# Prompt attention by pairs of heads, a staggered state-space layer, and the sample softmax in chunks

**Profile.** The page is one execution under the profiler, slowest core; times in us unless marked ns, Lnnn a source line. Parts: engine busy times, 40 slices in busy tenths (PEclk is TensorE's granted clock), DMA queues, the critical chain, the costliest instruction groups (busy, mean ns, idle before and its releaser), DMA issues.

```text
span 2526.9 us, 25527 instructions
## 1 busy us (share of the span) xinstructions
PE 1978.4 (78%) x8405; PEld 1131.3 (45%) x8406; DVE 911.3 (36%) x2218; ACT 682.6 (27%) x1036; POOL 212.9 (8%) x245
## 2 busy tenths in 40 slices
PE   3599994758975525998779869999962678999994
PEld 1355553536431113776446444444432344444443
DVE  2401228571628896543322330000026950000004
ACT  1301221103626633542210222122224131222222
POOL 0000000000130010003410000000020001000002
PEclk9699995557995556998889879999975778999996
DMA  6200001001147730005730078963241027678416
GB/s 229 110 0 4 5 5 29 5 10 20 34 132 271 270 126 1 1 1 200 249 125 0 2 268 288 363 224 138 83 143 52 5 93 275 223 262 322 157 50 222
DMA packets 150635, 315.66 MB, mean 125 GB/s; under 512 B 29693, under 2 KB 96761, under 8 KB 144393
## 3 DMA queue, kind: packets, MB, share of 16 engines
q1 hardware_dynamic: 114241, 186.04, 21.3%
q0 software_dynamic: 27088, 94.87, 10.9%
q10 hardware_dynamic: 9216, 33.56, 3.2%
HBM read 365.69 MB, written 48.58 MB: 164 GB/s over the span
## 4 chain that ended last, share of the span: by engine, by line
PE 46%; DVE 11%; DMA 3%; ACT 3%; issue 2%; POOL 1%; DVEq 0%; ACTq 0%; SPq 0%; POOLq 0%
PE ps L1973 18%; PE ps L1983 9%; PE ps L1712 5%; PE ps L1959 2%; PE ps L1628 2%; PE ps L1608 2%; DMA arena<-y_rows,slots 1%; PE ps L1919 1%; PE ps L1651 1%; DVE arena L2401 1%; PE ps L1618 1%; DVE arena L2078 1%; DVE arena L1403 1%; DVE hT L564 1%; PE ps L1672 1%
## 5 line engine op out<-in xcount | busy, mean ns | idle before, releaser
L1973 PE MATMUL ps<-arena,hT 128*128 x1024 | 454.5, 597 | 3.3 <-ACT hT L2030 3.3
L1973 PEld LDWEIGHTS ps<-arena,hT 128*128 128x128 f32 x1024 | 191.1, 192 | 221.4 <-issue 221.4
L1983 PE MATMUL ps<-arena,hT 128*128 x512 | 230.5, 593 | 2.3 <-ACT arena L2043 2.3
L2176 DVE TENSOR_TENSOR hT<-hT,ps 128x256 f32<-128x256 f32 x64 | 27.0, 421 | 465.7 <-ACT hT L2037 465.7
L437 PE MATMUL ps<-arena,hT 128*128 128x512 f32 (+5 forms) x576 | 171.2, 458 | 1.2 <-ACT arena L522 1.2
L1983 PEld LDWEIGHTS ps<-arena,hT 128*128 128x128 f32 x512 | 92.4, 190 | 95.5 <-issue 95.5
L2259 POOL DMA_INDIRECT hT<-h_rows,tok_of x64 | 60.1, 939 | 887.4 <-PE ps L1959 571.7
L437 PEld LDWEIGHTS ps<-arena,hT 128*128 128x128 f32 (+1 forms) x576 | 93.0, 182 | 74.3 <-issue 69.3
L2037 ACT ACTIVATE hT<-ps 128x256 f32<-128x256 f32 x64 | 24.6, 385 | 374.6 <-PE ps L1973 374.6
L1712 PE MATMUL ps<-hT,arena 128*128 128x352 f32 x384 | 115.9, 465 | 1.8 <-DVE hT L1848 1.8
L1386 ACT ACTIVATE arena<-arena,ints 128x768 f32<-128x768 f32 (+2 forms) x96 | 99.1, 1033 | 58.8 <-DVE ints L1433 46.6
(11 more groups left out here) (443 smaller groups left out, 2784.8 us busy)
## 6 DMA issues: line engine op xcount, KB each, us to landing
arena<-in_w_gate_dram SPq DMA_DIRECT2D x64, 1024.0 KB
arena<-in_w_up_dram SPq DMA_DIRECT2D x64, 1024.0 KB
arena<-in_w_down_dram SPq DMA_DIRECT2D x64, 1024.0 KB
arena<-in_w_ada_dram SPq DMA_DIRECT2D x40, 1024.0 KB, 5.0
y_rows<-arena ACTq DMA_DIRECT2D x64, 512.0 KB, 4.1
arena<-in_w_ada_dram SPq DMA_DIRECT2D x4, 2048.0 KB, 23.5
h_rows<-arena SPq DMA_DIRECT2D x16, 512.0 KB, 2.9
arena<-in_w_in_dram SPq DMA_DIRECT2D x1, 5408.0 KB, 29.9
```

Of the source, the lines that this page charges most:

```text
L1973: last = pe.matmul(ps[:, 2 + k % 2, :], v.xt[:, k % 2, d], v.w[:, bass.ds(slot + d * 512, 512)], start=(d == 0), stop=(d == DT - 1))
L1983: last = pe.matmul(ps[:, 5 + c, :], v.hidt[:, k % 2, f], v.w[:, bass.ds(slot + (4096 + f * D + c * 512), 512)], start=(f == 0), stop=(f == 1))
```

**Starting point.**

| what | value |
|---|---|
| median of 3 runs | 2531.02 us (2527.75 to 2531.57) |
| profiled execution, its own time | 2528.79 us |
| span of the profile | 2526.9 us |
| PE, DVE, ACT busy | 1978.4, 911.3, 682.6 us |
| mean granted PE clock | 0.848 |

**Task.**

```python
SEQ, DEC_BATCH, DEC_SEQ, PAST_LEN = 1024, 8, 4, 4096
SSM_GROUPS, SSM_GROUP, SSM_STATE = 32, 16, 64
N_HEADS, N_KV_HEADS, HEAD_DIM, TOPK_MAX = 8, 2, 64, 256

def s5_mixer(u, x0_re, x0_im, ...):
    abar_re, abar_im = mag * jnp.cos(li * dt), mag * jnp.sin(li * dt)
    bu_re = jnp.einsum('btgn,gpn->btgp', uf, bb_re)      # and bu_im
    _, _, xs_re, xs_im = lax.associative_scan(combine, (a_re, a_im, bu_re, bu_im), axis=1)
    y = (jnp.einsum('btgp,gnp->btgn', xs_re, c_re) - jnp.einsum('btgp,gnp->btgn', xs_im, c_im))
    y = y + d_skip * uf
    z = jax.nn.gelu(y)
    return z * jax.nn.sigmoid(z @ w_glu + b_glu), xs_re[:, -1], xs_im[:, -1]

def sparse_attend(q, k_sel, v_sel, valid):               # 4 query heads to each of 2 key heads
    s = jnp.einsum('btkgd,btnkd->btkgn', qg, k_sel) * hd ** -0.5
    s = jnp.where(valid[:, :, None, None, :], s, -jnp.inf)
    pr = jax.nn.softmax(s, axis=-1)
    return jnp.einsum('btkgn,btnkd->btkgd', pr, v_sel)
```

**Change tried.** There are three parts. (1) In the state-space layer `cap`, `ts` and `gs` exist twice, the inputs, rotations, output rows and response of quarter q+1 are formed around the scan of quarter q, and PE's products for `h` = 0 and 1 (rows 0 to 63 and 64 to 127) alternate. (2) Prompt attention takes two heads a step, one of each key head: scores from 64 rows each with no padded queries, and values with V as the stationary operand, each head into its own 64 rows. The result comes out turned, so it is divided by means of a broadcast of 1/sum by a product of ones with a diagonal. The scores of a pair take four banks and exist once. (3) In sample attention each chunk's copy also gives its maximum, and the exponential is cut into four quarters and a tail; ACT copies turned probabilities after the five.

```diff
@@ tensor_s5
+    def output(q, js):
+        pe.wait_ge(s["dve_sx"], q + 1)
+        pe.wait_ge(s["t_in"], 128 * (q + 1))
...
+        for j in js:
...
+            for h, rows in halves:
+                pe.matmul(big[h], v.ut[:, 8 * q + 2 * j + h], ts[:, 2 * j + h], start=True, stop=False)
+            for c in range(2):
+                for h, rows in halves:
+                    pe.matmul(big[h], v.sx[rows, c, j, 0:128], cap[rows, c, j, 1:9].rearrange("p t n -> p (t n)"),
+                              start=False, stop=(c == 1))
...
+    for q in range(NQ):
         if q + 1 < NQ:
             tensor_s5_output_rows(pe, m, s, v, q + 1)
+            turn_input(q + 1)
+            drive(q + 1)
+        output(q, (0, 1))
+        if q + 1 < NQ:
+            response(q + 1)
+        output(q, (2, 3))
@@ vector_s5
+    inputs(0)
+    rotations(0)
+    outputs(0)
+    responses(0)
+    for q in range(NQ):
...
         dve.wait_ge(s["pe_w"], q + 1)
         cmul(dve, ch, v.z[:, 0], v.z[:, 1], w[0], w[1], v.rt[:, 0], v.rt[:, 1], t4, conj=True)
...
+        if q + 1 < NQ:
+            inputs(q + 1)
...
+                ch.go(dve.tensor_tensor_scan(v.z[:, c, j], ...))
+        if q:
+            dve.wait_ge(s["pe_y"], q)
+        cmul(dve, ch, v.sx[:, 0, :, 1:129], v.sx[:, 1, :, 1:129], v.z[:, 0], v.z[:, 1], v.rt[:, 0], v.rt[:, 1], t4,
+             last=(s["dve_sx"], q + 1))
+        if q + 1 < NQ:
+            rotations(q + 1)
+            outputs(q + 1)
...
+        if q + 1 < NQ:
+            responses(q + 1)
@@ tensor_attend
+    def products(n):
+        i, g = n // 4, n % 4
+        if n:
+            pe.wait_ge(s["dve_s"], 2 * n)
+        for c in range(0, P * (i + 1), 512):
+            w = min(512, P * (i + 1) - c)
+            for hh in range(2):
+                rows = slice(64 * hh, 64 * hh + 64)
+                last = pe.matmul(ps[:, 2 * hh + c // 512, 0:w], m.allT[rows, Q_SLOT + g, i * P:(i + 1) * P],
+                                 m.allT[rows, K_SLOT, c:c + w], start=True, stop=True)
+        last.then_inc(s["pe_s"], 1)
...
+    def broadcast(i):
...
+        for hh in range(2):
+            last = pe.matmul(ps[64 * hh:64 * hh + 64, 6 + (i + 1) % 2, :], m.all_ones[:, 0:64],
+                             v.diag[:, 4 * hh:4 * hh + 4].rearrange("p g r -> p (g r)"), start=True, stop=True)
+    def values(n):
...
+        for k in range(i + 1):
+            for hh in range(2):
+                last = pe.matmul(ps[64 * hh:64 * hh + 64, 6 + i % 2, g * P:(g + 1) * P], m.v[:, k, 64 * hh:64 * hh + 64], v.pt[n % 2][:, hh, k],
+                                 start=(k == 0), stop=(k == i))
+    for n in range(PAIRS + 2):
+        if n < PAIRS:
+            products(n)
+        if 1 <= n <= PAIRS:
+            turn(n - 1, 0)
+        if n >= 2:
+            if n % 4 == 1:
+                broadcast(n // 4 - 1)
+            values(n - 2)
+        if 1 <= n <= PAIRS:
+            turn(n - 1, 1)
@@ vector_attend
+    for n in range(PAIRS + 3):
+        for hh in range(2):
+            if n < PAIRS:
...
+                dve.wait_ge(s["pe_s"], n + 1)
+                if n >= 2:
+                    dve.wait_ge(s["pe_pt"], 2 * (n - 2) + hh + 1)
+                ch(dve.tensor_tensor_reduce(v.p[n % 2][hh][:, 0:width], ps[:, 2 * hh:2 * hh + 2, :]..., mask_at(m, i), ...))
+                ch.mark(dve.tensor_scalar(v.nmx[:, k:k + 1], v.mx[:, k:k + 1], -SCALE, None, ALU.mult), s["dve_s"], 2 * n + hh + 1)
+            if 1 <= n <= PAIRS:
+                copy_turn(n - 1, hh)
+        if n % 4 == 0 and n:
...
+            ch.mark(dve.tensor_tensor(v.diag, m.ident..., v.rcp..., ALU.mult), s["dve_dg"], i + 1)
...
-            ch.mark(dve.tensor_copy(v.ps[:, 512 * c:512 * c + n], ps[:, ...]), s["dve_ss"], k + 1)
-        ch(dve.tensor_reduce(v.smx[:, 0:1], v.ps, AX, ALU.max))
+            ch.mark(dve.tensor_scalar(v.ps[:, 512 * c:512 * c + n], ps[:, ...], 1.0, None, ALU.mult, ALU.max,
+                                      accum_out=v.part_mx[:, c:c + 1]), s["dve_ss"], k + 1)
+        ch(dve.tensor_reduce(v.smx[:, 0:1], v.part_mx, AX, ALU.max))
@@ scalar_attend
-    pad_queries(act, ch, m, s, QPADS[0], Q_SLOT, 0, 6)
...
-        ch.mark(act.activation(v.ps, v.ps, ACT.Exp, bias=v.smx[:, 1:2], scale=SCALE, accum_out=v.srs[:, 0:1]), s["act_se"], half + 1)
+        for k, part in enumerate(score_parts(v)):
+            ch.mark(act.activation(part, part, ACT.Exp, bias=v.smx[:, 1:2], scale=SCALE, accum_out=v.part_sum[:, k:k + 1]), s["act_se"], 5 * half + k + 1)
```

More of the change, by code:

```diff
@@ L768, in tensor_s5, with turn_input @@
     last.then_inc(s["pe_steps"], 1)
-    for q in range(NQ):
-        if q == 0:
-            tensor_s5_output_rows(pe, m, s, v, 0)
+    def turn_input(q):
         pe.wait_ge(s["dve_bbp"], q + 1)
@@ L790, in tensor_s5 @@
                     g = 8 * q + 2 * j + h
-                    rows = slice(64 * h, 64 * h + 64)
[L792 to L796, removed]
+                    rows, at = slice(64 * h, 64 * h + 64), 32 * c + 8 * j
+                    last = pe.matmul(ps[rows, 7, at:at + 8], v.ws[:, c, j, rows], v.uts[:, g], start=True, stop=True)
@@ new lines, in drive, with response @@
+        last.then_inc(s["pe_w"], 1)
+    def response(q):
+        pe.wait_ge(s["dve_cap"], q + 1)
+        for j in range(4):
+            for c in range(2):
+                for h in range(2):
+                    rows = slice(64 * h, 64 * h + 64)
+                    last = pe.matmul(ps[0:GN, 3 + h, 128 * j:128 * j + 128], v.bb[rows, c, j],
+                                     v.cap[q % 2][rows, c, j, 0:8].rearrange("p t n -> p (t n)"), start=(c == 0), stop=(c == 1))
+        last.then_inc(s["pe_g"], 1)
@@ L805, in tensor_s5 @@
-        last.then_inc(s["pe_g"], 1)
+        cap, ts = v.cap[q % 2], v.ts[q % 2]
+        halves = [(h, slice(64 * h, 64 * h + 64)) for h in range(2)]
+        for j in js:
+            big = [ps[:, h, 128 * j:128 * j + 128] for h in range(2)]
+            small = [ps[32:32 + NB, 3 + h, 64 * j:64 * j + 64] for h in range(2)]
+            for h, rows in halves:
+                pe.matmul(big[h], v.ut[:, 8 * q + 2 * j + h], ts[:, 2 * j + h], start=True, stop=False)
+            for c in range(2):
+                for h, rows in halves:
+                    pe.matmul(big[h], v.sx[rows, c, j, 0:128], cap[rows, c, j, 1:9].rearrange("p t n -> p (t n)"),
+                              start=False, stop=(c == 1))
+            for h, rows in halves:
+                pe.matmul(small[h], v.uts[:, 8 * q + 2 * j + h], ts[:, 2 * j + h, 64:128], start=True, stop=False)
+            for c in range(2):
+                for h, rows in halves:
+                    last = pe.matmul(small[h], v.x0t[rows, c, 4 * q + j:128:16], cap[rows, c, j, 1:5].rearrange("p t n -> p (t n)"),
+                                     start=False, stop=(c == 1))
@@ L806, in tensor_s5 @@
+        if js[-1] == 3:
+            last.then_inc(s["pe_y"], 1)
+    tensor_s5_output_rows(pe, m, s, v, 0)
+    turn_input(0)
+    drive(0)
+    response(0)
+    for q in range(NQ):
         if q + 1 < NQ:
             tensor_s5_output_rows(pe, m, s, v, q + 1)
-        pe.wait_ge(s["dve_sx"], q + 1)
-        pe.wait_ge(s["t_in"], 128 * (q + 1))
[L811 to L824, removed]
@@ L1002, in vector_s5, with inputs @@
     t4 = [v.tmp[i][:, 0:512].rearrange("p (j e) -> p j e", j=4) for i in range(4)]
-    for q in range(NQ):
+    def inputs(q):
         js = slice(4 * q, 4 * q + 4)
@@ L1533, in attend_views, with half_turns @@
     return v
[L1536 to L1548, removed]
+PAIRS = 4 * (TT - 1)
+def half_turns():
+    at, turns = [0, 0], {}
+    for n in range(PAIRS):
+        blocks = n // 4 + 1
+        for hh in range(2):
+            parts = [(0, 0, 4), (1, 4, blocks - 4)] if blocks > 4 else [(hh, 0, blocks)]
+            turns[n, hh] = []
+            for bank, first, count in parts:
+                turns[n, hh].append((bank, first, count, at[bank]))
+                at[bank] += 1
+    return turns
+TURNS = half_turns()
 def turned(eng, s, half, c):
@@ L1585, in pool_attend, with score_parts @@
                                     bass.IndirectOffsetOnAxis(ap=m.rows_past[:, col:col + 1], axis=0)).then_inc(s[f"kv_in{n % 3}"], 16)
+def score_parts(v):
+    return [v.ps[:, 1024 * k:1024 * (k + 1)] for k in range(4)] + [v.ps[:, PAST:PAST + NT]]
 def chunk_of(v, n, b, g):
@@ L1595, in tensor_attend @@
     pe.wait_ge(s["dve_mask"], 7)
[L1596 to L1624, removed]
-            for g, first, blocks in turns(k_):
-                copied(pe, s, g)
-                for k in range(first, first + blocks):
-                    last = pe.matmul(ps[:, 6, h * HD:(h + 1) * HD], v.pt[:, k_ % 2, k], m.v[:, k, 64 * (h // 4):64 * (h // 4) + 64],
-                                     start=(k == 0), stop=(k == i))
-            last.then_inc(s["pe_pv"], 1)
-        if n >= 4 and (n - 4) % NH == NH - 1:
-            i = (n - 4) // NH
-            pe.wait_ge(s["dve_o"], i + 1)
```

(66 more changed lines are left out.)

212 lines of the change are left out of this document (95 added, 117 removed).

**Forecast.** The prediction took all three stages to lie one behind the other on the path that sets the end, so savings add up: 34 + 30 + 8 = 72 us, giving 2459 us, range 2425 to 2490.

**After the run.** Faster: a run takes 3.5% less time than it did.

The changed kernel takes 2442.21 us (2440.69 to 2444.82, 4 runs) against 2531.3 us of the kernel before: a ratio of 0.9651, 95% interval 0.9634 to 0.9668, or 89 us less. The forecast was 2459 us, 2425 to 2490.

A forecast was written before the change was run, and what follows sets the result against it.

The forecast's parts named there:

- Prompt attention, forecast 30 us: Prompt attention: 45 us off 188, less small blocks' lower gain and 1 to 2 us a block for diagonal and broadcast.
- a quarter off the 188 us stage: Prompt attention: two heads go from 8.3 us to a loop of about 6.2, which takes 45 us off.
- 15 us for small blocks and for the broadcast: Prompt attention: small blocks gain less, diagonal and broadcast cost 1 to 2 us a block, so 45 becomes 30 net.
- The loop over the single set of scores: Prompt attention: products, two maxima of some 1.5 us and a DVE copy stand in a loop of about 6.2 us.
- The reason given for the cheap scores: Prompt attention: a pair's scores go from 3.9 to 1.9 us if both halves of the array run together.
- The state-space layer, forecast 34 us: State-space layer: 24 us from three quarters at 8 each, and 10 us more in the last quarter.
- DVE alone would set the pace: State-space layer: with two copies DVE limits a quarter to about 38 us instead of 46.1.
- The mis-sized term of that sum: State-space layer: DVE's work in a quarter, put at about 34 us from 44.3 busy in 60.
- The step that failed: State-space layer: DVE waits 6.9 us until outputs let it write the next `cap`; two copies were to remove this.
- The 4 us of waiting for the response: State-space layer: with two copies, some 4 us of waiting for the response remain in DVE's 38 us quarter.
- Sample attention, forecast 8 us less: Sample softmax: maximum nearly vanishes, five exponentials cost 2 us more, transposes overlap, fewer final copies: 4 us a half.
- Slower through the clock: Prompt attention: PE gaps drop the clock from 1.00 to 0.53, 188 us become some 270, kernel about 2570; slower 0.04.

**Why the prediction was right in the whole and where its terms were off.**

The forecast was 72 us less, to 2459 us, in a range of 2425 to 2490; the change gave 89 us, 2442.21. That all three stages lie in line with the end was right: 87 us of the profile's difference is the sum of the stretches, and from the product with `w_out` on nothing changed (1224.9 and 1224.8 us). The total came closer than its terms, and that is in part luck: two stages gave 18 and 6 us more than forecast, the third 12 us less, and the mechanism of two of them was another.

**The main cause.** Prompt attention gave 48.1 us and the state-space layer 40.4. In prompt attention PE set the pace before and after. Its busy time in the stage fell from 178.1 to 130.7 us, 47 us, nearly all that the stage lost. For two heads of the last block, 8.8 us became 5.9: counted from start to start, the scores went from 3.5 to 1.9 us, the values from 3.5 to 1.9, and the turns from 1.7 to 2.0. In the state-space layer the products of the two halves now alternate on PE, which made the outputs of a quarter short; that alone gave 51 us, and the stagger beside it cost part of it.

**Prompt attention, forecast 30 us, measured 48.1.** The forecast took a quarter off the 188 us stage, put at 45 us (a quarter is 47), since two heads would go from 8.3 to 6.2 us, less 15 us for small blocks and for the broadcast. Both terms were off. Two heads of the last block took 8.8 us and take 5.9, a third less; the 8.3 came from a head whose values were still the shorter ones of the block before. The sixth and seventh blocks, each from its first score to that of the next, went from 26.7 to 18.8 us and from 30.4 to 21.3, 30% less. At 30% the whole stage would have lost 57 us. The first four blocks gained less, as was forecast (60.8 to 47.5 us, 22%), and so did the last one with the tail of the stage (49.5 to 38.5), but that makes 9 us in all, not 15. The broadcast is in them: its products took 9.5 us of PE where the turns that they replace took 5.1, and PE waited 3.5 us for the diagonal, 2.3 of them at the end of the stage. The loop over the single set of scores, forecast at 6.2 us a pair, did not set the pace: a pair of the last block takes 5.9 us, which is its PE work end to end.

The reason given for the cheap scores failed too. The prediction had both halves of the array run together. With the heads one after the other in the scores and the values, the score products kept their cost (26.1 against 26.0 us for the largest group), and only the values rose, from 40.7 to 60.4 us; the stage rose by 18.2 to 160.7 us. A record over 64 rows of float32 costs half of one over 128 rows without any alternation: 0.25 us for 512 columns, where the zero-padded one of 128 rows took 0.49. The padded queries, half of them zeros, were the waste. Of the stage's 48 us, 18 are the alternation of the values; the other 30 are everything else of the pairs, in the last block 1.6 us a pair from the scores and 0.2 from V as the stationary operand. No run takes these 30 apart further.

How the array gets the half price, and why alternation helps the values, is not shown by these runs. The Trainium skill, TensorEngine Tiling (Array Packing), "Key Properties", says that different tiles can load weights and multiply in parallel; the values' 40.7 against 60.4 us are in line with that. But each alternation also changed which result the products add to one after the other, and a rival that no run separates fits as well: adding to one and the same result in a row is slow. The scores, each of which has its own result, gained nothing from alternation. Of the state-space layer's outputs, those that use all 128 rows at once still went from 1.38 to 1.12 us for four records at the same clock.

**The state-space layer, forecast 34 us, measured 40.4, by another road.** The forecast gave the gain to the second copies and the stagger: DVE alone would set the pace at 38 us a quarter, 34 of work and 4 of waiting. The pace is 35.2 us and DVE does set it. The mis-sized term of that sum is DVE's work: 34 us was scaled from a window of 60 us, and from one quarter's outputs to the next it was 30.7 before and is 30.9 now; the waits are 3.1 us a quarter. Three periods gave some 32 us (they were 45.7 us on average) where 24 were forecast, the end gave 14 (DVE's last wait fell from 26.8 to 13.1) where 10 were, and the first quarter, by subtraction, took some 5 back. Yet the stagger was not needed. With the alternation of the halves alone, and single tiles as before, the layer took 146.5 us, 11 less than the change has, and the kernel 2429.2 us. The step that failed is that DVE's wait for the single tile would stay without a second copy. DVE asks for the tile 14.9 us after the outputs start, and the outputs, forecast to shrink from 21 to 14 us, would already have been over. Measured they went from 21.6 to 9.5 us. At the clock of before (0.50) the forecast size would have held: one of four parts took 3.3 us, 13 us in all. But the granted clock rose to 1.00 some 4 us into the alternating outputs, and stayed at 0.50 through the 21.6 us of sequential ones. So DVE's 6.9 us wait vanishes with no second tile, and with it the 7 us that it waited for input products behind the outputs in PE's queue. PE still waits 12 to 14 us a quarter for the spread response, and with DVE as the limit that wait costs nothing.

The 4 us of waiting for the response, which the forecast named, are real, 12.5 us in four quarters, and they are the stagger's own: it puts the copy of the response right behind the rows from which PE makes it, where the old order had the rotation and the scan in between. With the copy moved behind the rotation of the same quarter the waits were gone and the layer took 145.2 us, the kernel 2431.1 us. With the stagger and no alternation the layer took 168.5 us. So alternation alone is worth 51 us, the stagger alone 29, both as written 40, both with the copy moved 53. Nearly all is to be had from the change of order on PE.

**Sample attention, forecast 8 us less, measured 3.9 more.** The maximum by chunks did what was forecast: each softmax gap is 3.8 us shorter, 7.6 in all. The scores of the first half took that back with 7.8 us, the value stretches with 3.4, and the rest is 0.3.

First, and missed altogether, the two heads of a pair land in other rows, so half of `w_out` is loaded by two DMAs that each write 64 partitions. They stand ahead of the key gathers, and the first 8 us moved 175 in place of 321 GB/s, with the DMA engines as busy; PE waited 9.9 us for its keys in place of 4.2. The other 2 us of the first scores came at a lower clock behind this wait (0.52 from 1090 to 1100 us, where it had been 0.76 from 1176 to 1184). With two loads of the same size to all 128 partitions the first 8 us moved 326 GB/s, the wait was 4.0 us and the stage 136.4 us, 6.8 less. The Trainium skill, SBUF — State Buffer, "Door 1: The DMA port swizzle", says that partitions 0 to 63 reach only 8 of 16 ports, and its section "Can I just issue two DMAs to hit both halves?" that two transfers to the two halves do not make up for it; the measured 175 against 321 GB/s agrees with both.

Second, the value stretches, from the first value product to the last turn, were 2.2 and 1.2 us longer than before. Their cause is open. The granted clock was 0.53 in the first 5.8 us of the first one (1128.2 to 1134.0), where it had been 0.76 in the first 5 before, and PE now turns the first probabilities and then idles 3 us for ACT. But with one exponential, where the clock was 0.74 in the first 5 us, that stretch took 19.7 us against 19.9, so the lower clock in its first microseconds is not what made it long. The exponential in quarters was worth nothing that can be seen: with one exponential the stage took 142.3 us, since ACT runs all five before it copies the turned probabilities, and kernels that left the stage alone spread from 140.6 to 143.6 us.

**Slower through the clock, priced at 2570 us.** It did not come. PE was busy 88 of the 90 us from 955 to 1045 us in prompt attention, and the granted clock was 1.00 there.

**What to carry to other kernels.**

The longest wait of an engine need not be the one that costs: here PE's 12 us for the spread response was harmless, and making PE's outputs short removed DVE's shorter waits without a second buffer. Try the order of the matrix products first (halves of rows or columns in turn, no zero padding), and price a software pipeline by what its new order puts directly between a producer and its consumer. Before paying for a second buffer, compare when the buffer is asked for with when its reader is through. When a layout changes, follow it to every load that fills it, as a load to 64 partitions holds up whatever queues behind it.

**What the runs showed of the hardware.**

- Each float32 product of the program leaves two records in the trace, each turn one. A record over 64 rows and 512 columns took 0.25 us and one over 128 rows 0.49, both at full granted clock; the first took as long whether the products alternated between the two halves of rows or not.
- Order did matter where products add to one result in a row: the values of a pair took 3.33 us with one head after the other and 1.97 in turn, at full clock, and one of four parts of the outputs 5.4 and 3.3 us at 0.50. Whether the halves then run side by side, or repeated adding to one result is what was slow, is not shown.
- PE can be busy without a gap and stay at the lower clock: sequential outputs kept it busy 21.6 of 21.6 us at 0.50. In the same place, after the same 12 us of idle PE, alternating ones were at 1.00 from 433.6 us on, 4.3 us into the outputs. Order alone does not decide it: elsewhere sequential products ran 6 us at 1.00 and alternating ones 6.7 us near 0.50, and with the stagger the mean granted clock from 465 to 500 us was 0.65 with either order.
- Loads of `w_out` to 64 partitions each kept the DMA engines as busy and moved about half as much: 175 against 321 GB/s in the first 8 us, and 326 with the loads to all 128 partitions.
